# Eight sums of squares on TensorE, each one tile behind the side-by-side products, in place of a GpSimd pre-addition

### What does this kernel compute?

```python
def rms_norm(x, w):
    xf = x.astype(jnp.float32)
    y = xf * lax.rsqrt(jnp.mean(xf * xf, axis=-1, keepdims=True) + EPS)
    return (y * w.astype(jnp.float32)).astype(x.dtype)

h = rms_norm(x, pre_ffn_norm)          # post -> up
u = causal_dwconv(h @ w_up, ffn_conv_w, ffn_conv_b)
...
x = x + even_mixer(rms_norm_2(x, mix_norm_even[i]), ...)   # post -> sb: h @ w_in
x = x + conv_ffn(rms_norm_2(x, ffn_norm[layer]), ...)      # later -> up: h @ w_up, twice
x = x + odd_mixer(rms_norm_2(x, mix_norm_odd[i]), ...)     # later -> gla: h @ w_in
```

### Which lines change?

The helper `later_pool` and its semaphore are gone, and GpSimd adds no squares. TensorE sums all eight squares: inside `fan`, behind the products of tile k it sums square k-1, and square 7 comes behind the last tile. The five places (two behind "post", three "later") all take this path.

```diff
-        def fan(pe, c, hi, lo, ready, after=None):
+        def fan(pe, c, hi, lo, ready):
...
                     if k == KD - 1:
                         last.then_inc(unit_done, 1)
-                if after and k in after:
-                    after[k]()
+
+                if k:
+                    later_pe(pe, c["norm"], k - 1)
+            later_pe(pe, c["norm"], KD - 1)
...
-            rms_act(act, c["ssum"] + KD - POOLED + 1, c["rms"], D)
+            rms_act(act, c["ssum"] + KD, c["rms"], D)
...
-        def later_pool(pool, c):
-            for k in range(1, POOLED):
-                pool.wait_ge(sq_ready, c["sq"] + k + 1)
-                if k > 1:
-                    pool.wait_ge(sq_added, c["add"] + k - 1)
-                nc.gpsimd.tensor_tensor(tile(squares, 0), tile(squares, 0), tile(squares, k), ALU.add).then_inc(sq_added, 1)
-
-        def later_pe(pe, c, k0=POOLED, k1=KD):
-            for k in range(k0, k1):
-                pe.wait_ge(sq_ready, c["sq"] + k + 1)
-                nc.tensor.matmul(ss[:, :], ones, tile(squares, k), start=k == POOLED, stop=False).then_inc(sq_summed, 1)
-            if k1 < KD:
-                return
-            pe.wait_ge(sq_added, c["add"] + POOLED - 1)
-            nc.tensor.matmul(ss[:, :], ones, tile(squares, 0), start=False, stop=True).then_inc(sq_summed, 1)
+        def later_pe(pe, c, k):
+
+            pe.wait_ge(sq_ready, c["sq"] + k + 1)
+            nc.tensor.matmul(ss[:, :], ones, tile(squares, k), start=k == 0, stop=k == KD - 1).then_inc(sq_summed, 1)
...
         def first_units(pe, c):
-            fan(pe, c, HH, HL, (h_ready, c["h"] - KD), {KD - 2: lambda: later_pe(pe, c["norm"], POOLED, KD - 1)})
-            later_pe(pe, c["norm"], KD - 1)
+            fan(pe, c, HH, HL, (h_ready, c["h"] - KD))
```

More of the change, by code:

```diff
@@ L144, in program @@
         sq_ready, sq_summed, rms_ready = sem("sq_ready"), sem("sq_summed"), sem("rms_ready")
-        sq_added = sem("sq_added")
         hn_ready, hh_ready, h_ready = sem("hn_ready"), sem("hh_ready"), sem("h_ready")
@@ L290, in scaled_dve @@
                                                       op0=ALU.mult, op1=ALU.mult).then_inc(hn_ready, 1)
-        POOLED = 4
         def later_act(act, c, gain, made):
@@ L2000, in program @@
         FIRST = {("project1", None): 1, ("down", True): 0, ("project", "MH"): 2, ("down", False): 0, ("project", "HH"): 0}
-        n = dict(next_first=None, u=0, t=0, sq=0, rms=0, hn=0, h=0, ffn=0, pair=0, scaled=0, ssum=0, add=0, hh=0, tap=0, conv=0, x=0, w8=0, w11=0)
+        n = dict(next_first=None, u=0, t=0, sq=0, rms=0, hn=0, h=0, ffn=0, pair=0, scaled=0, ssum=0, hh=0, tap=0, conv=0, x=0, w8=0, w11=0)
         made = lambda k: (x_loaded[k // 2], 16)
         stages = []
-        LATER = (("sq", KD), ("ssum", KD - POOLED + 1), ("add", POOLED - 1), ("rms", 1), ("hh", KD), ("h", KD))
+        LATER = (("sq", KD), ("ssum", KD), ("rms", 1), ("hh", KD), ("h", KD))
         for at_, (kind, arg) in enumerate(plan):
@@ L2159, in _ @@
                     norm_pool(pool, c)
[L2160 to L2163, removed]
                 elif kind == "l1":
```

### What did one profiled run look like?

One profiled execution on the slowest core, in us unless ns is written; L12 is line 12 of the kernel. 1 busy time (PEld: TensorE's weight loads), 2 busy tenths in 40 slices (PEclk: granted clock), 3 DMA queues, 4 the chain that ended last, 5 costly groups with the idle time before them and its releaser, 6 DMA issues.

```text
span 2432.2 us, 29410 instructions
## 1 busy us (share of the span) xinstructions
PE 2307.3 (95%) x10652; PEld 1835.6 (75%) x10652; DVE 1163.9 (48%) x1476; ACT 941.8 (39%) x1374; POOL 407.5 (17%) x327
## 2 busy tenths in 40 slices
PE   7899999989898999999899999999999988999999
PEld 4777777777776788877666678888877856788887
DVE  3444444456544566622532256664235435566622
ACT  4444444434243444422355544443133233444421
POOL 1233333221200122200120012221000001222200
PEclk9999999999999999999999999999999998999999
DMA  4111111111122233322111123333212212233322
GB/s 145 36 44 34 35 43 34 44 44 56 58 78 78 76 96 95 111 95 72 68 50 29 35 78 97 95 103 107 92 61 87 78 35 78 78 95 95 113 94 70
DMA packets 46302, 177.13 MB, mean 73 GB/s; under 512 B 5136, under 2 KB 5136, under 8 KB 46224
## 3 DMA queue, kind: packets, MB, share of 16 engines
q1 hardware_dynamic: 46224, 176.06, 22.7%
HBM read 173.94 MB, written 2.10 MB: 72 GB/s over the span
## 4 chain that ended last, share of the span: by engine, by line
PE 85%; ACT 6%; DVE 4%; issue 2%; POOL 1%; DMA 0%; ACTq 0%; DVEq 0%; SPq 0%; POOLq 0%
PE acc L245 20%; PE acc L247 20%; PE acc L246 20%; PE bank L1459 3%; PE bank L1452 2%; PE bank L1002 1%; PE acc L1947 1%; PE acc L1945 1%; PE acc L1946 1%; ACT whi L182 1%; PE bank L221 1%; PE bank L1026 1%; PE bank L222 1%; PE bank L223 1%; PE bank L320 1%
## 5 line engine op out<-in xcount | busy, mean ns | idle before, releaser
L245 PE MATMUL acc<-HH,whi 128*128 128x512 f32 x1688 | 684.4, 405 | 24.8 <-POOL HL L337 18.0
L247 PE MATMUL acc<-HH,wlo 128*128 128x512 f32 x1688 | 662.8, 393 | 0.0
L246 PE MATMUL acc<-HL,whi 128*128 128x512 f32 x1688 | 662.4, 392 | 0.0
L182 ACT ACTIVATE whi<-raw 128x1024 fp32r<-128x1024 f32 (+1 forms) x296 | 327.8, 1108 | 748.3 <-PE acc L247 717.0
L188 DVE TENSOR_TENSOR wlo<-raw,whi 128x1024 fp32r<-128x1024 f32 (+1 forms) x296 | 410.9, 1388 | 386.1 <-ACT whi L182 386.1
L245 PEld LDWEIGHTS acc<-HH,whi 128*128 128x128 f32 x1688 | 319.8, 189 | 102.8 <-POOL HL L337 18.1
L247 PEld LDWEIGHTS acc<-HH,wlo 128*128 128x128 f32 x1688 | 319.5, 189 | 68.7
L246 PEld LDWEIGHTS acc<-HL,whi 128*128 128x128 f32 x1688 | 320.1, 190 | 63.0 <-issue 3.4
L245 PE MATMUL acc<-FH,whi 128*128 128x512 f32 x528 | 211.3, 400 | 0.0
L247 PE MATMUL acc<-FH,wlo 128*128 128x512 f32 x528 | 208.5, 395 | 0.0
L246 PE MATMUL acc<-FL,whi 128*128 128x512 f32 x528 | 208.5, 395 | 0.0
(11 more groups left out here) (341 smaller groups left out, 2908.4 us busy)
## 6 DMA issues: line engine op xcount, KB each, us to landing
raw<-w SPq DMA_DIRECT2D x258, 512.0 KB, 3.6
raw<-w SPq DMA_DIRECT2D x48, 704.0 KB, 4.1
X<-x SPq DMA_DIRECT2D x4, 512.0 KB, 7.6
out<-X SPq DMA_DIRECT2D x8, 256.0 KB, 5.4
cst<-cst SPq DMA_DIRECT2D x1, 960.0 KB, 5.1
small<-small SPq DMA_DIRECT2D x1, 512.0 KB, 4.4
par<-par SPq DMA_DIRECT2D x1, 457.0 KB, 5.8
```

Source lines behind the costliest of these rows:

```text
L182: nc.scalar.activation(hi[:, 0:kt * P], raw[u % RAW][:, 0:kt * P], ACT.Copy).then_inc(w_hi_ready, 1)
L245: nc.tensor.matmul(a[:, :], wh, tile(hi, k), start=start and k == 0, stop=False)
L246: nc.tensor.matmul(a[:, :], wh, tile(lo, k), start=False, stop=False)
L247: last = nc.tensor.matmul(a[:, :], wl, tile(hi, k), start=False, stop=stop and k == kt - 1)
```

### What were the times without the change?

| what | value |
|---|---|
| time, median of 3 runs | 2433.18 us (2431.31 to 2436.58) |
| the profiled execution's own time | 2434.0 us |
| its span | 2432.2 us |
| granted TensorE clock, mean | 0.981 |
| TensorE (PE) busy | 2307.3 us, 95% |
| VectorE (DVE) busy | 1163.9 us, 48% |
| ScalarE (ACT) busy | 941.8 us, 39% |
| GpSimd (POOL) busy | 407.5 us, 17% |
| chain that ended last, by engine | PE 85%, ACT 6%, DVE 4%, issue 2%, POOL 1% |

### Did it help?

New time over old: 1.0042, so close to no change.

The change made the kernel slower: 2442.19 us (median of 7 runs, 2439.48 to 2445.49) against 2430.97 us (7 runs, 2429.89 to 2436.58), a ratio of 1.0042 with a 95% interval of 1.003 to 1.0054, so about 10.2 us by the ratio; the two medians lie 11.2 us apart. The profiled execution took 2443.4 us, with a span of 2441.6 us against 2432.2.

A forecast was written before the change was run, and what follows sets the result against it. TensorE was taken to bound the kernel where the change acts; 3 x 2.58 + 2 x 0.8 = 9.3 us more gave 2442.5 us, 0.38% slower, with a range of 2438.5 to 2446 us.

The forecast's parts named there:

- The price of a sum, 0.86 us, read from three in a row: Between two product matmuls enclosing three sums: 3.04 us, less two pitches of 0.23 us, leaves 2.58 us, 0.86 each.
- Spreading the sums costs nothing: In all five places: spreading the sums out adds nothing, and no sum waits for its square, made a tile earlier.
- The three "later" places pay in full, 2.58 us each: In the three "later" places TensorE multiplies without a wait, so the added sums cost 2.58 us in each.
- The two "post" places pay 0.8 us each, as TensorE's waits for HL of some 1.8 us go: In the two "post" places some 1.8 us of idling, overlap and restarts goes: 0.8 us more instead of 2.58, twice.
- The waits go because GpSimd is silent: VectorE then needs 2.1 us a tile, TensorE 2.95: In the "post" places, without the adds, VectorE needs about 2.1 us per tile, TensorE about 2.95, so HL waits go.
- The stages behind start that much later and give nothing back: Stages behind the five places start later by the added time; nothing there waits for the scale while spare banks last.

### Why was the prediction right, and where it was off?

The main cause: TensorE does 15 more float32 sums of squares, three in each of five places, at 0.86 us each, and it had no idle time to do them in but for about 1.8 us in each of two places. These two are the "post" places, where VectorE also makes `x` tile by tile and TensorE waited for HL, the low part of its operand that VectorE makes; the other three are the "later" places. The sum forecast 9.3 us and 2442.5 us; measured were about 10.2 us (ratio 1.0042, 1.003 to 1.0054) and 2442.19 us. That the time itself was met to 0.3 us is luck: the forecast stood on a median of 2433.18 us from three launches, and with seven it is 2430.97, so the medians lie 11.2 us apart. The traced spans differ by 9.4 us and the five places by 10.2; by its interval the growth lies between 7 and 13 us.

- **The price of a sum, 0.86 us, read from three in a row.** Right. A lone one between products measured 0.86, seven in a row 6.01 us together. With every sum done twice the kernel took 2477.03 us, the five places growing by 34.2 us for 40 sums.
- **Spreading the sums costs nothing.** Right. With seven of the eight sums in one row ahead of the last tile's products the "later" places stayed within 0.06 us of the changed kernel's, the "post" places were 0.15 and 0.19 us shorter, and the kernel took 2443.81 us (ratio to the kernel before 1.0048, 1.0031 to 1.0065).
- **The three "later" places pay in full, 2.58 us each.** Right: 2.60, 2.69 and 2.54 us. PE was busy from end to end there in both traces.
- **The two "post" places pay 0.8 us each, as TensorE's waits for HL of some 1.8 us go.** The mechanism was right, the size off. In the kernel before with GpSimd's additions left out, five sums still on TensorE, the places lost 1.78 and 2.12 us and no wait was left. But the change cost 0.94 and 1.42 us. The missing term is the clock: in the second "post" place most of the first products start 0.43 us apart, at the lower level (granted clock 0.50, 1.2 GHz), and then 0.23 us; eight slow distances before, twelve after, each 0.2 us dearer, about 0.8 us against the 0.6 us missed. The forecast took that slow beginning as the same in both kernels; why it lasted longer is open.
- **The waits go because GpSimd is silent: VectorE then needs 2.1 us a tile, TensorE 2.95.** Enough, but not needed. With the additions run again beside the eight sums, into an unread tile, three of VectorE's x tiles in each "post" place took about 1.77 us again, TensorE did not wait for them, and no place grew. TensorE's own added sums had put it behind VectorE, so the sums fill the waits with or without the additions.
- **The stages behind start that much later and give nothing back.** Right but for the clock. The stages whose clock stayed agree to 0.2 us (232.50 and 232.65, 355.44 and 355.61, 355.44 and 355.49 us). The stage behind the first place was 2.25 us shorter (clock 0.99, then 1.00), the gated-attention stage 1.55 us longer (0.96, then 0.95). Both shifts came in more than one launch: all four kernels with eight or more sums took 362.95 to 363.11 and 249.9 to 250.2 us there, both traces of the kernel before 365.2 and 248.5. They nearly cancel in the two spans; that they do was luck, and the forecast had no term for them.

Such shifts hid a gain elsewhere. With GpSimd's additions left out of the kernel before the "post" places were 3.9 us shorter together, but the kernel took 2431.62 us (ratio 0.9996, 0.9987 to 1.0006). In its trace the gated-attention stage took 3.3 us more, at a clock of 0.94 instead of 0.96, and the span was still 2.3 us shorter; why the median shows none of that is open. Why the clock fell more there is open too. The start of the stage alone does not tell: with every sum done twice it began 27 us later than in the changed kernel and took 249.9 us against its 250.1.

### What carries over to other kernels?

On an engine that is busy from end to end, as TensorE here, added work cost its start-to-start distance times its count, and its placement made no difference; read that distance between the neighbours' starts, not from the printed duration (0.59 us here for each of two records that cost 0.43). An addition taken from an engine that is not the limit pays only if it made the limiting engine wait, so look for those waits first: here some 1.8 us in each of two places against 2.58 us of new work in each of five. Check a saving of a few microseconds by stage as well as in the total, since a stage whose work is unchanged can move as much with TensorE's clock.

### What did the runs show of the hardware?

- A GpSimd addition of 1.32 us stretches a VectorE addition with two inputs in SBUF from 0.68 to 1.77 us, 1.1 us more for each of three in a "post" place. The Trainium skill, "GPSIMD Engine Reference", section "8. Key points", says that GpSimd shares its SBUF interfaces with VectorE and contends with VectorE instructions that have two SBUF inputs; the traces agree, in the kernel before and with the additions put back, and in the changed kernel and the others without them these tiles never took over 0.70 us.
- In the profiled launches the granted clock's course repeated: two traces of each of two kernels agreed to 0.1 us in every stage, also in those that ran partly at the lower level. The Trainium skill, "TensorE: Matmul & The Clock Gate", section "What's actually happening", calls the number of slow matmuls variable from run to run; the two pairs of traces here differ from that, and the spread of the launches without a trace (2429.2 to 2436.8 us for the kernel before) leaves room for it.
- From one kernel to another a stage with unchanged work moved by up to 3.3 us along with its granted clock, as much as the saving itself. What sets it is not shown: the stretch ahead of the first place, which follows no changed work, was 2.2 and 2.8 us shorter than in the changed kernel in two of its variants (774.33 and 773.67 against 776.48 us).
